# Weight order in an eight-core attention block: light chunks spread over the heavy ones, one attention's key and value chunks in a row

### What does this kernel compute?

```python
xn = rms_norm(h, norm1_g[l])
proj = xn @ w_in[l]                       # 2048 x 10240
q_da, k_da, v_da, q_na, k_na, v_na, gate_da, gate_na = jnp.split(proj, split_pts, axis=-1)
...
o_da = diff_attention(q_da, k_da, v_da, lam, slopes)
y_da = rms_norm(o_da, da_out_norm_g[l]) * (1.0 - lam_init) @ w_branch_da[l]
o_na = neighbourhood_attention(q_na, k_na, v_na, na_rpb[l])
y_na = o_na @ w_branch_na[l]
mixed = jax.nn.sigmoid(gate_da) * y_da + jax.nn.sigmoid(gate_na) * y_na
h = h + mixed @ w_out[l]
h = h + peer_ffn(rms_norm(h, norm2_g[l]), ...)   # 16 experts for each of 8 heads of a token
```

### Which lines change?

The order of the chunks changes: in the `k` stage every second `k` chunk is followed by its queries and one `gate_da` chunk; in the `v` stage two or three of the 12 left `gate_da` and the first 8 `gate_na` chunks stand ahead of each `v` chunk; the 16 `kv_na` chunks have nothing between them, and the last 8 `gate_na` chunks follow as before. The gate sums now begin in bank `side` in the `k` stage, so the mean-square sum and the shared row are made in `turn0`. The exponential of the first gate is taken inside the `v` stage, and the two engines' cuts are counted anew.

```diff
--- before.py
+++ after.py
@@ -69,18 +69,22 @@
 WHOLE = TILES - SPLIT
 
 
+LIGHT = (3, 2, 3, 2, 2, 3, 2, 3)
+
+
 def chunk_order():
 
     order = []
     for j in range(KC // 2):
         order += [("k", j), ("q", 2 * j), ("q", 2 * j + 1)]
-    for j in range(KC // 2):
-        order += [("gate_da", 2 * j), ("gate_da", 2 * j + 1), ("v", j)]
-
-    order += [("gate_na", 0), ("gate_na", 1)]
-    for j in range(KC):
-        order += [("kv_na", j)] + [("gate_na", 2 + j // 2)] * (j % 2 == 1 and j < 12)
-    order += [("gate_na", j) for j in range(8, KC)]
+        if j % 2:
+            order.append(("gate_da", j // 2))
+    rest = [("gate_da", j) for j in range(4, KC)] + [("gate_na", j) for j in range(KC // 2)]
+    for j, count in enumerate(LIGHT):
+        order += rest[sum(LIGHT[:j]):sum(LIGHT[:j]) + count] + [("v", j)]
+
+    order += [("kv_na", j) for j in range(KC)]
+    order += [("gate_na", j) for j in range(KC // 2, KC)]
     order += [("branch_da", j) for j in range(KC // 2)] + [("branch_na", j) for j in range(KC // 2)]
     order += [("out", j) for j in range(KC)] + [("query", j) for j in range(KC)]
     return order
@@ -525,7 +529,11 @@
             turned_keys(act, "K1", kt[:, 4:8, 0:128], 4, 128)
             cut_high(2)
             turned_keys(act, "K3", kt[:, 4:8, 128:240], 4, 112)
-            cut_high(2)
+            cut_high(1)
+            act.wait_ge(ev["neg_ready"], 1)
+            act.wait_ge(chunk_used, DONE["gate_da"])
+            act.activation(gate1[:], side[:], ACT.Exp, scale=neg_rstd[:]).then_inc(ev["gate1_exp"], 1)
+            cut_high(1)
 
             def exponent(c):
 
@@ -550,9 +558,6 @@
             exponent(2)
             cut_high(1)
             assert cuts[0] == FIRST_CUT["kv_na"]
-            act.wait_ge(ev["neg_ready"], 1)
-            act.wait_ge(chunk_used, DONE["gate_da"])
-            act.activation(gate1[:], side[:], ACT.Exp, scale=neg_rstd[:]).then_inc(ev["gate1_exp"], 1)
             cut_high(1)
 
 
@@ -565,9 +570,9 @@
             turned_p(2)
             cut_high(1)
             exponent(3)
-            cut_high(3)
+            cut_high(5)
             turned_p(3)
-            cut_high(7)
+            cut_high(5)
 
 
             act.wait_ge(ev["pv_da_done"], 1)
@@ -713,7 +718,7 @@
             dve.wait_ge(ev["marks"], MARKS)
             dve.wait_ge(ev["ms_done"], 1)
             for n, ((first, size), one_of) in enumerate(((TILE_A, ident), (TILE_B, ident), (TILE_C, same_token), ((0, OWN), same_token))):
-                dve.tensor_tensor_reduce(ms_pick[:, n, 0:size], side[:, first:first + size], one_of[:, 0:size], 1.0, 0.0,
+                dve.tensor_tensor_reduce(ms_pick[:, n, 0:size], turn0[:, first:first + size], one_of[:, 0:size], 1.0, 0.0,
                                          ALU.mult, ALU.add, ssq[:, n:n + 1]).then_inc(ev["diag_done"], 1)
 
             cut_low(5)
@@ -730,15 +735,15 @@
                                      ALU.add, ALU.subtract).then_inc(ev["row_parts"], 1)
             dve.wait_ge(ev["rstd_ready"], 1)
             dve.tensor_scalar(neg_rstd[:], rstd[:, 3:4], -1.0, None, ALU.mult).then_inc(ev["neg_ready"], 1)
-            cut_low(2)
+            cut_low(4)
             dve.wait_ge(ev["rows_wide"], 1)
             for s in range(2):
                 half = slice(s * DH, (s + 1) * DH)
-                dve.tensor_copy(qk_gain[half, :], side[half, half]).then_inc(ev["rows_out"], 1)
-            dve.tensor_copy(o_gain[:], side[:, 2 * DH:2 * DH + P]).then_inc(ev["rows_out"], 1)
-            dve.scalar_tensor_tensor(pv_sign[:], side[:, 2 * DH + P:2 * DH + P + 1], pick[:, 1:2], pick[:, 0:1], ALU.mult, ALU.add) \
+                dve.tensor_copy(qk_gain[half, :], turn0[half, half]).then_inc(ev["rows_out"], 1)
+            dve.tensor_copy(o_gain[:], turn0[:, 2 * DH:2 * DH + P]).then_inc(ev["rows_out"], 1)
+            dve.scalar_tensor_tensor(pv_sign[:], turn0[:, 2 * DH + P:2 * DH + P + 1], pick[:, 1:2], pick[:, 0:1], ALU.mult, ALU.add) \
                 .then_inc(ev["rows_out"], 1)
-            cut_low(FIRST_CUT["v"] - 12)
+            cut_low(FIRST_CUT["v"] - 14)
 
             cut_low(2)
 
@@ -1111,18 +1116,22 @@
 
                     pe.wait_ge(ev["marks"], MARKS)
                     pe.wait_ge(ev["part_copied"], 1)
-                    pe.matmul(side[:, 0:L], same_token[:], part[:], start=True, stop=True).then_inc(ev["ms_done"], 1)
+                    pe.matmul(turn0[:, 0:L], same_token[:], part[:], start=True, stop=True).then_inc(ev["ms_done"], 1)
                 elif j == 5:
                     pe.wait_ge(const_in, ALL_CONSTS)
+                    pe.wait_ge(ev["diag_done"], 4)
                     pe.matmul(turn0[:, 0:L], same_token[0:OWN, :], near_rows[:, 0:L], start=True, stop=True)
                     pe.matmul(turn0[:, L:L + NA_KEYS], same_token[0:OWN, :], near_rows[:, L:L + NA_KEYS], start=True, stop=True) \
                         .then_inc(ev["near_wide"], 1)
-                    pe.wait_ge(ev["diag_done"], 4)
+                elif j == 6:
+                    pe.wait_ge(ev["near_out"], 2)
                     pe.wait_ge(ev["ones_row_set"], 1)
                     pe.wait_ge(ev["row_parts"], 3)
-                    pe.matmul(side[:, 0:2 * DH + P + 1], ones_row[:], shared_row[:], start=True, stop=True).then_inc(ev["rows_wide"], 1)
+                    pe.matmul(turn0[:, 0:2 * DH + P + 1], ones_row[:], shared_row[:], start=True, stop=True).then_inc(ev["rows_wide"], 1)
                 for k in (2 * j, 2 * j + 1):
                     grouped("q", k, own_x(k), turn1, k == 0, k == KC - 1)
+                if j % 2:
+                    grouped("gate_da", j // 2, own_x(j // 2), side, j == 1, False)
 
             def scores(c):
 
@@ -1143,12 +1152,10 @@
 
 
             for j in range(KC // 2):
-                if j == 0:
-
-                    pe.wait_ge(ev["rows_out"], 4)
-                    pe.wait_ge(ev["near_out"], 2)
-                for k in (2 * j, 2 * j + 1):
-                    grouped("gate_da", k, own_x(k), side, k == 0, k == KC - 1)
+                for name, k in ORDER[used[0]:used[0] + LIGHT[j]]:
+                    if (name, k) == ("gate_na", 0):
+                        pe.wait_ge(ev["gate1_exp"], 1)
+                    grouped(name, k, own_x(k), side, (name, k) == ("gate_na", 0), (name, k) == ("gate_da", KC - 1))
                 if j == 0:
                     pe.wait_ge(ev["k_out"], 3)
                 rows_da("v", j)
@@ -1192,12 +1199,8 @@
                 ins.then_inc(ev["pv_da_done"], 1)
 
 
-            pe.wait_ge(ev["gate1_exp"], 1)
             near = (0, NA_KEYS)
             for name, k in ORDER[DONE["v"]:DONE["kv_na"]]:
-                if name == "gate_na":
-                    grouped(name, k, own_x(k), side, k == 0, k == KC - 1)
-                    continue
                 if k == 0:
 
                     pe.wait_ge(ev["v_out"], 2 + GROUPS)
@@ -1205,7 +1208,7 @@
                 for c in range(2):
                     ins = three_products(k, c, ((near, 1024 * c),), k == KC - 1)
                 ins.then_inc(chunk_used, 1)
-                if k == 1:
+                if k == 2:
                     turn_p(3)
                 elif k == 5:
                     pe.wait_ge(free_of("P3"), TURN["P3"] // 2 + 1)
```

### What did one profiled run look like?

The page is one execution under the profiler, slowest core; times in us unless marked ns, Lnnn a source line. Parts: engine busy times, 40 slices in busy tenths (PEclk is TensorE's granted clock), DMA queues, the critical chain, the costliest instruction groups (busy, mean ns, idle before and its releaser), DMA issues.

```text
span 627.4 us, 6055 instructions; the slowest of 8 cores (622.0 to 627.4 us)
## 1 busy us (share of the span) xinstructions
PE 454.5 (72%) x2432; PEld 197.1 (31%) x2432; DVE 221.1 (35%) x397; ACT 130.1 (21%) x224; POOL 86.8 (14%) x122
## 2 busy tenths in 40 slices
PE   1878996999998888765657556653777575766665
PEld 1445553655654555310001002221222111121211
DVE  3612332532348466530000002140963434343434
ACT  4311223332355454210000003000311010110101
POOL 1400151010010032101010003020121111111110
PEclk9888998899999998875566556565585556555566
DMA  8999999999999999999999999989999999999994
GB/s 226 330 327 333 320 336 336 343 315 329 331 338 336 335 342 334 337 333 341 341 337 337 338 338 340 340 291 319 332 332 326 338 343 332 344 333 340 337 336 172
DMA packets 25056, 204.97 MB, mean 327 GB/s; under 512 B 3102, under 2 KB 3520, under 8 KB 4292
## 3 DMA queue, kind: packets, MB, share of 16 engines
q0 software_dynamic: 12384, 121.64, 57.6%
q1 hardware_dynamic: 12644, 82.95, 39.7%
HBM read 204.31 MB, written 0.26 MB: 326 GB/s over the span
## 4 chain that ended last, share of the span: by engine, by line
DMA 63%; PE 29%; DVE 3%; issue 3%; ACT 1%; POOL 0%; POOLq 0%; SPq 0%; DVEq 0%; ACTq 0%
DMA w_slot<-in_weights 39%; DMA uv_slot<-in_experts,expert 19%; PE kv L1046 11%; PE kv L1051 5%; DMA uv_slot<-in_experts,last_rows 3%; PE side L1030 2%; PE kv L1341 2%; PE mid L1352 2%; PE mid L1066 2%; PE kv L1030 1%; PE turn L1030 1%; DMA hid<-in_hid 1%; DVE w_lo L683 1%; ACT w_hi L463 1%; PE kv L1294 1%
## 5 line engine op out<-in xcount | busy, mean ns | idle before, releaser
L999 DVE CUSTOM_DVE_ANT_0 junk<-uv_slot,kv 128x1024 f32<-128x1024 f32 x64 | 75.6, 1218 | 119.1 <-DMA uv_slot<-in_experts,expert 93.4
L683 DVE TENSOR_TENSOR w_lo<-w_slot,w_hi 128x1024 fp32r<-128x1024 f32 x64 | 77.0, 1235 | 110.6 <-ACT w_hi L463 110.5
L463 ACT ACTIVATE w_hi<-w_slot 128x1024 fp32r<-128x1024 f32 x64 | 65.5, 1052 | 120.2 <-DMA w_slot<-in_weights 118.2
L1046 PE MATMUL kv<-w_hi,tok_hi 128*128 128x512 f32 (+1 forms) x192 | 67.2, 434 | 29.8 <-DVE tok_lo L698 12.8
L363 POOL DMA_DIRECT2D w_slot<-in_weights x52 | 27.7, 534 | 287.9 <-PE side L1030 77.0
L1046 PE MATMUL kv<-w_hi,tok_lo 128*128 128x512 f32 (+1 forms) x192 | 63.8, 415 | 0.0
L1051 PE MATMUL kv<-w_lo,tok_hi 128*128 128x512 f32 (+1 forms) x192 | 58.4, 414 | 4.0 <-DVE w_lo L683 3.9
L1352 PE MATMUL mid<-uv_slot,z 128*32 128x512 f32 x256 | 58.2, 1000 | 2.1 <-DMA uv_slot<-in_experts,last_rows 2.1
L1341 PE MATMUL kv<-xp,sel_high 96*128 96x512 f32 x64 | 36.0, 680 | 31.2 <-DVE dot L999 31.2
L1046 PEld LDWEIGHTS kv<-w_hi,tok_hi 128*128 128x128 f32 (+1 forms) x192 | 35.0, 193 | 58.4 <-issue 41.2
L1341 PE MATMUL kv<-xp,sel_low 96*128 96x512 f32 x64 | 34.1, 649 | 25.2 <-DVE dot L999 25.0
(11 more groups left out here) (227 smaller groups left out, 288.3 us busy)
## 6 DMA issues: line engine op xcount, KB each, us to landing
w_slot<-in_weights SPq DMA_DIRECT2D x76, 1024.0 KB, 21.1
w_slot<-in_weights POOLq DMA_DIRECT2D x52, 1024.0 KB, 19.4
hid<-in_hid SPq DMA_DIRECT2D x4, 544.0 KB, 11.2
uv_slot<-in_experts,expert POOLq DMA_INDIRECT x30, 24.9
h_own<-in_h_own SPq DMA_DIRECT2D x1, 256.0 KB
out_h<-out_sb SPq DMA_DIRECT2D x1, 256.0 KB, 2.0
rpb<-in_rpb SPq DMA_DIRECT2D x1, 224.0 KB
subk<-in_subk SPq DMA_DIRECT2D x1, 128.0 KB
```

The lines of the kernel that those rows point to most:

```text
L463: act.activation(w_hi[i % SPLITS][:], w_slot[n % RING][:, first:first + 1024], ACT.Copy).then_inc(ev["hi_ready"], 1)
L683: dve.tensor_tensor(w_lo[i % SPLITS][:], w_slot[n % RING][:, first:first + 1024], w_hi[i % SPLITS][:].bitcast(F32), ALU.subtract).then_inc ...
L999: dve.tensor_tensor_reduce(junk[:, half], uv_of(i)[:, half], kv[:, half], 1.0, 0.0, ALU.mult, ALU.add, dot[:, i, b:b + 1]).then_inc(ev["do ...
L1046: pe.matmul(kv[0:size, base + 512 * h:base + 512 * (h + 1)], tok[:, k, first:first + size], hi[:, 512 * h:512 * (h + 1)], start=k == 0 and ...
```

### How long did it take before?

| what | us |
|---|---|
| time, median of 3 | 627.63 (627.22 to 628.66) |
| the profiled execution: time | 629.21 |
| its span on the slowest core, core 7 | 627.4 (the 8 cores: 622.0 to 627.4) |
| TensorE matmul busy in the span | 454.5 |
| VectorE, ScalarE, GpSimd busy | 221.1, 130.1, 86.8 |
| share of DMA in the chain that ended last | 63% |

### Did it help?

The kernel now needs 1.8% more time.

The changed kernel takes 642.51 us (median of 5, 639.48 to 647.77), the kernel before beside it 628.66 us. The ratio is 1.0176 with a 95% interval of 1.0115 to 1.0236: slower by 7 to 15 us. A ratio here leaves out executions in which one die (cores 0 to 3, or 4 to 7) was held back at a lower clock, while a median counts them, so the two need not match to the last digit.

The account below looks back on a forecast made before the run. The prediction took the weight stream as the bound, with DMA engines full. It counted 0.6 us regained in the k and v stages and no cost elsewhere, giving 627.0 us, range 624.6 to 629.2 us.

Parts of the forecast that it names:

- The kernel is bound by the weight stream, and no byte moves.: 16 to 400 us: DMA engines 0.98 to 1.01 busy at about 322 to 343 GB/s; the same 128 chunks stay.
- The row of kv_na chunks is even: 49 us of TensorE, about 50 us of VectorE, 50 us of loads.: 16 successive kv_na chunks: TensorE near 49 us, VectorE 39.5 us of cuts plus some 10, loads 50 us, so even.
- The ring of eight hides some 20 us, and eight light chunks follow.: At the 16 kv_na chunks: eight chunks in flight were to hide some 20 us of lag, with eight light chunks afterwards.
- The k and v stages: about 10.2 us per heavy chunk against 10.9, TensorE keeps up.: k and v stages: with 3.5 chunks to a heavy one, TensorE needs about 10.2 us against 10.9 us of loads.
- Up to 2 us come back there from a slightly higher rate.: k and v stages: 322 to 326 GB/s rising to about 336 over some 48 us; at most 2 us, 0.6 counted.
- The side sums in the turn bank cost nothing.: Side sums moved to the turn bank: no cost that the prediction could see.
- The way to be slower: VectorE and attention waits delay kv_na chunks, then second attention's keys; ring fills before gate chunks: 630.5 us; over 0.2% slower, 0.17.

### Why was the prediction wrong?

The main cause of the 13 to 14 us: with the 16 key and value chunks of the second attention in a row, nothing is left to hide the stalls in the row's first half, TensorE frees the ring's slots too late, and the weight stream stops, down to 29 GB/s between 240 and 244 us. Four gate chunks put back between the first eight took the ratio to the kernel before from 1.0196 to 1.0001 on one chip. With the row kept and two of its stalls (the first attention's values, the first gate's sigmoid) moved behind it, the kernel took 627.88 us, against 637.86 us with only GpSimd's copies moved. On cores with a mean granted clock of 0.73 or more the change cost 10 to 11 us, and 2.4 us with either cure. The row put into the kernel before, without the new k and v stages, cost 4.9 us on such cores: there the row starts behind eight light chunks and less late, which may be the reason, but was not tried.

- *The kernel is bound by the weight stream, and no byte moves.* Right for the kernel before, and the reason why it was the wrong place to stop: a saturated stream has nothing to win and everything to lose. The DMA share fell to 0.58 from 240 to 256 us, and the three windows from 224 us lost 14.2 us of loads, about what the span grew by.
- *The row of kv_na chunks is even: 49 us of TensorE, about 50 us of VectorE, 50 us of loads.* This is the step that failed. It added busy times of engines that wait for each other. The row took 61.9 us. The steady pace was as forecast, 2.75 us a chunk against 2.8; most of the rest were waits and half clock: 3 us for the values to leave the kv bank, 2.2 us behind the 3.35 us reciprocal, and 5.3 us where the cuts stood behind the work on the attention's values and the products after it ran at half clock.
- *The ring of eight hides some 20 us, and eight light chunks follow.* TensorE came to the row late already: the last v chunk was used 8.6 us after it had landed (199.6 to 208.2 us), and a slot that comes free late gives its load late, so each stall counts. Light chunks behind the row cannot give back a load that was not issued in it. What hid the same stalls before were the gate chunks, two ahead of the kv_na chunks and six among them: each brings a load of 3.12 us for 0.93 us of TensorE, 2.2 us of slack, 17.5 us for eight.
- *The k and v stages: about 10.2 us per heavy chunk against 10.9, TensorE keeps up.* Right for the work: 10.5 us with three gate chunks, 9.6 us with two, and at the end of both stages it waited longer for loads than before (25.86 and 20.97 us against 12.94 and 16.92). *Up to 2 us come back there from a slightly higher rate.* Wrong on the whole: at 64 to 80 us the rate rose from 322 to 332 GB/s, but at 128 to 160 us it fell from 324 and 326 to 303 and 300, 3.3 us of loads. With the first 8 gate_na chunks put ahead of the row alone, and these stages as before, a core at the same clock had 338 and 336 GB/s there, so the dent belongs to the new stages. It stands at the first v chunk, where the gap between two loads of GpSimd is 17.55 us, against 14.74 us before. What it costs in the end, and what makes it, is open: the kernel with four gate chunks in the row has the same stages and a ratio of 1.0001, yet 2.4 us more than before on cores at one clock.
- *The side sums in the turn bank cost nothing.* Not tried alone, but the kernel with four gate chunks put back has them there and comes within 2.4 us of the kernel before.
- *The way to be slower* was named: VectorE and the attention's waits make the row late and the ring starves. Its place was put behind the row, at the second attention's keys, and its price at 3 us. It was in the row, and its cures took away 8 to 9 us. I gave it too small a chance because the sum looked even.

The Trainium skill, "TensorE: Matmul & The Clock Gate", section "Architectural detail: the array is 16× 32×32, not 1× 128×128", says that ScalarE and VectorE take their instructions strictly in order. The trace agrees: the cut that TensorE needed started at 221.96 us, when the reciprocal ahead of it (218.60 + 3.35 us) had ended, though its high part had been cut by 215.3 us. One long operation for a later stage thus holds up the whole stream of cuts.

### What carries over to other kernels?

When the load engines are busy all the time, an order of work is to be judged by the longest stretch in which slots come free slower than loads take, stalls included, not by the sum of busy times over a stage. Light chunks are slack, and slack is worth most right where the fixed stalls are: four in the first half of the row, with four left behind it, did what eight behind it could not. Taking all of them from behind the row is no cure either: it dug a hole of 7.1 us where the second attention runs. If heavy chunks must stand together, the attention's work and long vector operations first have to move out from between them.

### What was not expected of the hardware?

TensorE's clock showed a level in busy stretches that the profile of before did not have. With the order of before up to the row, and only the row new, the slowest core was granted 0.81 from 128 to 192 us, between the levels of 1.2 and 2.4 GHz (0.50 and 1.00), while TensorE was busy all the time, and core 0 of the same execution was granted 1.00 up to 176 us. The profile of before has no such stretch: all eight cores were granted 1.00 from 128 to 176 us. The chain of the slowest core:

```profile
130.11 2.32 PE kv L1045 x8
132.43 1.05 PE kv L1050 x4
...
141.20 2.32 PE kv L1045 x8
```

A v chunk with two gate chunks and a turn took 11.09 us there (130.11 to 141.20), against 9.37 us at full clock, so TensorE falls behind in a stage where it had kept pace, and the load rate was 306, 304 and 282 GB/s in the three windows from 128 us. The Trainium skill, "TensorE: Matmul & The Clock Gate", section "Seeing it yourself", tells of a limiter that takes a whole die to 13/16 of its clock when three of its cores run dense matmuls. The level fits, 0.81; that a whole die goes together does not, for in this execution, with all four cores of the die busy throughout from 128 to 176 us, cores 2 and 3 were granted 0.81 and cores 0 and 1 1.00. And the products slowed by less than the clock: four in 1.05 us against 0.93 us, a factor of 1.13, not 1.23.
